# A table of relative biases, mirrored by transfers instead of by TensorE

**Trace summary.** The page is one execution under the profiler, slowest core; times in us unless marked ns, Lnnn a source line. Parts: engine busy times, 40 slices in busy tenths (PEclk is TensorE's granted clock), DMA queues, the critical chain, the costliest instruction groups (busy, mean ns, idle before and its releaser), DMA issues.

```text
span 1026.7 us, 15465 instructions
## 1 busy us (share of the span) xinstructions
PE 997.2 (97%) x6376; PEld 714.2 (70%) x6377; DVE 524.5 (51%) x1049; ACT 375.8 (37%) x687; POOL 57.2 (6%) x53
## 2 busy tenths in 40 slices
PE   8999999999998999999999999999999999999994
PEld 7999999999998999998974444444444444444432
DVE  5999455767588966765686222322222222222223
ACT  5655535656576734345331111211121111111112
POOL 0001102333200000000020000000000000000000
PEclk9999999999999999999999999999999999999998
DMA  8564534333343545557837999999999999999972
GB/s 303 204 221 154 202 107 145 127 132 130 130 180 123 194 176 199 212 205 321 344 140 277 420 420 420 420 420 420 421 418 420 420 419 421 420 420 420 420 305 82
DMA packets 41654, 290.86 MB, mean 283 GB/s; under 512 B 4712, under 2 KB 5872, under 8 KB 6896
## 3 DMA queue, kind: packets, MB, share of 16 engines
q1 hardware_dynamic: 40800, 284.62, 69.7%
q0 software_dynamic: 784, 5.24, 1.3%
HBM read 288.78 MB, written 1.06 MB: 282 GB/s over the span
## 4 chain that ended last, share of the span: by engine, by line
PE 85%; DVE 9%; ACT 2%; issue 2%; DMA 1%; SPq 0%; ACTq 0%; DVEq 0%
PE stream L1538 22%; PE stream L1856 21%; PE stream L1880 11%; PE stream L1563 9%; PE work L1845 6%; DVE w_lo L966 3%; DVE acc L1003 3%; PE stream L1805 2%; DMA raw<-in_wdense 1%; PE stream L1806 1%; PE stream L1808 1%; PE stream L1810 1%; PE work L1664 1%; PE work L1640 1%; PE work L1831 1%
## 5 line engine op out<-in xcount | busy, mean ns | idle before, releaser
L966 DVE TENSOR_TENSOR w_lo<-raw,w_hi 128x1024 fp32r<-128x1024 f32 x142 | 171.5, 1227 | 61.4 <-ACT w_hi L668 61.3
L1856 PE MATMUL stream<-ring,xg 128*64 128x512 f32 x640 | 197.0, 592 | 0.8 <-issue 0.8
L668 ACT ACTIVATE w_hi<-raw 128x1024 fp32r<-128x1024 f32 x142 | 147.1, 1052 | 53.3 <-DMA raw<-in_wdense 39.2
L1538 PE MATMUL stream<-xT_hi,w_hi 128*128 128x256 f32 x560 | 160.4, 286 | 1.3 <-DVE w_lo L966 1.3
L1538 PE MATMUL stream<-xT_lo,w_hi 128*128 128x256 f32 x560 | 157.9, 282 | 0.0
L1538 PE MATMUL stream<-xT_hi,w_lo 128*128 128x256 f32 x560 | 157.8, 282 | 0.0
L1856 PEld LDWEIGHTS stream<-ring,xg 128*64 128x64 f32 x640 | 63.0, 137 | 91.5 <-issue 90.3
L1538 PEld LDWEIGHTS stream<-xT_hi,w_hi 128*128 128x128 f32 x560 | 106.1, 189 | 6.1 <-issue 3.5
L1538 PEld LDWEIGHTS stream<-xT_hi,w_lo 128*128 128x128 f32 x560 | 105.9, 189 | 0.0
L1538 PEld LDWEIGHTS stream<-xT_lo,w_hi 128*128 128x128 f32 x560 | 105.6, 189 | 0.2 <-issue 0.2
L1415 DVE TENSOR_TENSOR hh<-h,stream 128x256 f32<-128x256 f32 x32 | 13.5, 421 | 172.3 <-ACT h L895 172.3
(11 more groups left out here) (384 smaller groups left out, 2055.0 us busy)
## 6 DMA issues: line engine op xcount, KB each, us to landing
ring<-in_wstream SPq DMA_DIRECT2D x120, 1024.0 KB, 13.9
raw<-in_wdense SPq DMA_DIRECT2D x73, 1024.0 KB, 4.8
place_e<-in_wstream SPq DMA_DIRECT2D x24, 1024.0 KB, 14.8
place_m<-in_wstream SPq DMA_DIRECT2D x12, 1024.0 KB, 12.6
place_c<-in_wstream SPq DMA_DIRECT2D x12, 1024.0 KB, 14.1
place_w<-in_wstream SPq DMA_DIRECT2D x12, 1024.0 KB, 13.8
place_x<-in_wstream SPq DMA_DIRECT2D x12, 1024.0 KB, 15.3
ln<-in_lnp POOLq DMA_DIRECT2D x3, 1024.0 KB, 7.0
```

The lines of the kernel that those rows point to most:

```text
L668: nc.scalar.activation(w_hi[:, q % ROUNDED, :], raw[:, q % 6, :], ACT.Copy).then_inc(w_rounded, 1)
L966: tt(w_lo[:, q % 6, :], raw[:, q % 6, :], w_hi[:, q % ROUNDED, :].bitcast(F32), ALU.subtract).then_inc(w_rest, 1)
L1538: last = mm(S[n % 4][:, 0:SEQ], w[:, b, :], a[:, kb, :], start=(kb + j == 0), stop=(kb == chunks * KB - 1 and j == len(parts) - 1))
L1856: last = mm(S[2][e * SLOTS:(e + 1) * SLOTS, :], feature_block(buf, kb)[:, col + e * SLOTS:col + (e + 1) * SLOTS], tiles[e][kb // 4][:, kb ...
```

**Starting point.**

| | us |
|---|---|
| time, median of 3 runs (1027.52 to 1029.41) | 1029.14 |
| profiled execution, its own time | 1028.95 |
| span of the profile | 1026.7 |
| TensorE busy (matmul) | 997.2 (97%) |
| VectorE busy | 524.5 (51%) |
| ScalarE busy | 375.8 (37%) |

**Computes.**

```
dist = (q0 + arange(128))[:, None] - arange(kend)[None, :]
bias = rel_bias[t5_bucket(maximum(dist, 0))]           # 32 buckets, 8 heads
logits = where(dist >= 0, logits + bias, -inf)
p = softmax(logits); attn = p[:, :, 0] - lam * p[:, :, 1]
```

**Change tried.** The 8 rows go to memory as before (now `rel_rows`). Behind tile 8 a transfer from memory to memory repeats them 128 times (`rel_scratch`, 8 x 128 x 384 elements). Behind tile 12 a third transfer reads that table with a step of 383 elements per partition, from element 127 on, straight into rel: partition p reads its row from 127 - p on. The flip matmuls, their copies on ScalarE and the two waits on them are gone, and VectorE waits for the third transfer ahead of the attention.

```diff
-        rel_flipped = sb("rel_flipped", [P, DIFF_HEADS, SEQ], H)
...
-        rel_scratch = nc.dram_tensor("rel_scratch", [DIFF_HEADS, 384], F32, kind="Internal").ap()
+        rel_rows = nc.dram_tensor("rel_rows", [DIFF_HEADS, 384], F32, kind="Internal").ap()
+        rel_scratch = nc.dram_tensor("rel_scratch", [DIFF_HEADS, P, 384], F32, kind="Internal").ap()
...
                 if m == 7:
                     sp.wait_ge(rel_cp, 1)
-                    sp.dma_start(rel_scratch, bds[0:DIFF_HEADS, :]).then_inc(rel_ld, 16)
+                    sp.dma_start(rel_rows, bds[0:DIFF_HEADS, :]).then_inc(rel_ld, 16)
                 if m == 8:
                     sp.wait_ge(rel_ld, 16)
-                    sp.dma_start(rel_flipped[:],
-                                 bass.AP(rel_scratch.tensor, 0, [[1, P], [384, DIFF_HEADS], [1, SEQ]])
+                    sp.dma_start(rel_scratch.rearrange("h r j -> r h j"), rel_rows.unsqueeze(0).to_broadcast([P, DIFF_HEADS, 384])
+                                 ).then_inc(rel_ld, 16)
+                if m == 12:
+                    sp.wait_ge(rel_ld, 32)
+                    sp.dma_start(rel[:],
+                                 bass.AP(rel_scratch.tensor, P - 1, [[383, P], [384 * P, DIFF_HEADS], [1, SEQ]])
                                  ).then_inc(rel_ld, 16)
...
             for h in range(6):
                 leave("k", h, kT[:, h, :])
-            for k in range(4):
-                act.wait_ge(flip_mm, k + 1)
-                nc.scalar.activation(rel[:, 2 * k:2 * k + 2, :], W[k][:].rearrange("p (h k) -> p h k", h=2), ACT.Copy
-                                     ).then_inc(flip_cp, 1)
-
             leave("k", 6, kT[:, 6, :])
...
             chunk_rests(out_index("v", 5))
-            ve.wait_ge(flip_cp, 4)
+            ve.wait_ge(rel_ld, 48)
...
-            pe.wait_ge(rel_ld, 32)
+            feature_major("k", 6, xT_r)
+
             pe.wait_ge(rel_cp, 1)
             pe.wait_ge(a_done, 1)
-            for k in range(4):
-                mm(W[k][:], flip, rel_flipped[:, 2 * k:2 * k + 2, :], start=True, stop=True).then_inc(flip_mm, 1)
-            feature_major("k", 6, xT_r)
-
-            pe.wait_ge(flip_cp, 4)
             mm(W[0][:, 0:SSD_HEADS], strict, a_v[:, 0, :], start=True, stop=True).then_inc(end_mm, 1)
```

More of the change, by code:

```diff
@@ L329, in layer_kernel @@
         strict = cs[:, C_STRICT:C_STRICT + P]
-        flip = cs[:, C_FLIP:C_FLIP + P]
         ones = cs[:, C_ONES:C_ONES + P]
@@ L363, in layer_kernel @@
         rel_mm = sem("rel_mm")
-        flip_mm = sem("flip_mm")
         dt_mm = sem("dt_mm")
@@ L399, in layer_kernel @@
         small_exp = sem("small_exp")
-        flip_cp = sem("flip_cp")
         seg_exp = sem("seg_exp")
```

**Effect.** Run time stayed within half a per cent, down by 0.2%.

The changed kernel takes 1026.15 us (median of 16 runs, 1024.94 to 1028.37) and the kernel before, run beside it, 1028.83 us (16 runs, 1026.25 to 1029.41). The ratio is 0.998 with a 95% interval from 0.9973 to 0.9987: 1.3 to 2.8 us faster. The gain is real, but smaller than the 3.43 us of the sum; whether it exceeds 0.2% the interval leaves open.

What follows compares the result with a forecast made beforehand. The prediction took TensorE to bound the kernel where work is removed: 1029.14 us less 3.43 for the flip, with nothing added for the transfers, gives 1025.7 us, between 1022.8 and 1029.3 us.

Steps and rivals of the forecast that it cites:

- the 3.43 us of the sum: Between the sixth and seventh k blocks: removing the flip's eight matmul records saves 3.43 us of TensorE's stream, reaching the end.
- the price of zero: Convolution stage and beside tile 12: the larger table write and the second read add nothing to the time.
- the slack that it went by: Convolution stage: the weight tile issued at 50.84 us, first read at 59.01, has about 3.4 us to spare.
- 1.7 us for the extra 0.52 MB: Convolution stage, at 44.7 us: table traffic grows from 1.0 to 1.57 MB, taking 1.7 us at 313 to 321 GB/s.
- The feared crawl from memory to memory: Before tiles 9 and 10: write takes some 20 us, VectorE idles about 8, end near 1034; slower by over 0.2%: 0.10.

**Why the prediction was right in direction and too large.**

**The cause of the gain.** The kernel is faster because the flip has left TensorE's stream. The prediction took the flip for 3.43 us of TensorE's own time, with TensorE the limit of its stage. That holds: TensorE reaches the next small matmul 3.54 us earlier (126.70 instead of 130.24 us). And with one more edit to the changed kernel, ScalarE's exponential moved ahead of a rounding, the transposes behind it begin 3.63 us earlier, in a kernel of 1025.07 us (ratio 0.9967, 0.9956 to 0.9977).

**The step that failed: that ScalarE isn't the limit beside the flip, that the stream behind it stays limited by TensorE, and that so the whole 3.43 us reach the end.** The flip had been covering a landing. ScalarE's order is: copy the seventh k block, round the next weight chunk, make the exponential decay_end. TensorE's fourth cb block has to wait for that exponential, since it overwrites the bank that the exponential reads. With the flip in the way the chunk had landed when ScalarE came to it. Without it ScalarE waits 1.67 us for the tile; the exponential, whose input is begun at 126.70 us, runs at 129.91, and TensorE's fourth block follows the third by 1.91 us where 0.65 had been enough: 1.26 us given back. The stage keeps 2.19 us (135.94 to 133.75). With the exponential put ahead of the rounding, the fourth block followed after 0.65 us again and the transposes began at 132.31 us, another 1.44 earlier; the same swap in the kernel before left the time as it was (ratio 1.0003, 0.9994 to 1.0013). So the give-back is the order of two instructions on ScalarE, brought to light by the change. The trace of the kernel before had a sign of it: at the two tiles ahead of the flip ScalarE's rounding waited 1.52 and 1.59 us for its weights.

The Trainium skill, "PSUM — Partial Sum Buffer", section "Engine vs sequencer instructions", says that ScalarE's queue is strictly first in, first out. This trace agrees: the exponential didn't pass the rounding that waited for its tile, and began at 129.91 us, 0.96 us after the rounding's start.

**The transfers: the price of zero was right, the slack that it went by wasn't.** The prediction gave the weight tile issued at 50.84 us 3.4 us to spare, since it took the rounding at 59.01 us for its first reader. That is the reader of the tile's second half; the first half is rounded at 56.04 us, and landing in 4.8 us the tile had 0.4 us to spare. The prediction's 1.7 us for the extra 0.52 MB came near: at like time of issue the tile landed 1.4 to 1.9 us later with the larger transfers than without (7.4 against 6.0, 6.7 against 4.8 us). That is more than the slack, and in the kernel after the rounding begins at 58.85 behind a wait of 2.79 us. What took up the delay was ScalarE's lead: the chunk rounded at 56.04 us, done at 57.1, is taken up by VectorE only at 61.2, so ScalarE may be 4 us late. The prediction didn't count on this lead; in that the zero was luck. The larger transfers alone, with the flip kept, gave a ratio of 0.9997 (0.9988 to 1.0006). The feared crawl from memory to memory, 20 us long, didn't come.

**The measured 2.68 us.** The stage yields 2.2 us, and runs of like clock differ by 1.9 to 2.1. The rest of the 2.68 is where the medians fall: the runs of each kernel form groups 1.2 to 1.7 us apart, near the 1.7 us that one stretch at half clock costs, and the median of before lies inside its upper group, which has 9 of its 16 runs, while that of after lies in the gap between its two larger groups of 8 and 7. These counts show no sign that the change makes the stretches rarer, and 16 runs a side don't settle it.

**What to carry to other kernels.**

Before counting a removed piece of TensorE as won, look at what the other engines waited for during it: a load that landed behind it comes into view as soon as it goes, and everything that stands behind that load in an engine's order becomes late with it. A small step that the limiting engine waits for, if only for the bank that it frees, belongs ahead of a bulk step that may wait for a transfer. And the slack of a tile is read from its first reader, found by counting the order of the reads, and then from how far that reader is ahead of the next.

**What the runs showed of the hardware.**

A stretch at half clock comes in some runs of a program and not in others. Of 24 runs of the kernel before, those with a mean granted clock of 0.996 took 1026.0 to 1026.2 us, those with 0.994 or 0.995 took 1027.1 to 1027.6, and those with 0.992 or 0.993 took 1028.5 to 1029.4. The amount of idle time ahead of it doesn't decide it here: from 318 to 326 us TensorE is busy 5.29 of 8 us in the profiled runs of the kernel before, of the kernel after and of the kernel before with the larger transfers alone, and from 326.5 to 329.3 us the granted clock is 0.50 in the first and 1.00 in the other two. The Trainium skill, "TensorE: Matmul & The Clock Gate", section "Part 1: The HAM clock gate", knows 1.2 and 2.4 GHz as the two levels; the trace agrees, with 0.50 inside the stretch and 1.00 around it.

Copying 12 KB to 1.57 MB from memory to memory, in pieces of 1.5 KB, delayed the 1 MB weight tile issued behind it: it landed in 6.7, 7.1 and 7.4 us in the three kernels with the copy, and in 4.8 and 6.0 us in the two that read 1.0 MB of table there instead. The core's total traffic doesn't set the runs apart: from 50 to 55 us it was 359 GB/s in the kernel after, and 321 and 365 GB/s in the two with the smaller read, the kernel before and the same with ScalarE's two instructions swapped.
